# Weighting expert rows on leaving PSUM and adding them into the output by an accumulating indirect transfer, with no combine stage

### What does this kernel compute?

```python
h2 = rms_norm(x, norm2_g[l]) * (1 + scale2) + shift2
...
weights = jax.nn.softmax(top_logits, axis=-1) * group_p      # (tokens, 2)
gates = jnp.einsum('tk,tke->te', weights, jax.nn.one_hot(expert_ids, N_EXPERTS, dtype=f32))
y = jnp.zeros(h.shape, f32)
for e in range(N_EXPERTS):
    act = jax.nn.silu(h @ w_gate[e]) * (h @ w_up[e])         # width 512
    y = y + gates[:, e:e + 1] * (act @ w_down[e]).astype(f32)
...
x = x + gate2 * y
```

### Which lines change?

The unused slots get tokens as well, and the slot's weight (`gate`, zero for an unused slot) is kept by slot. The result of a tile is multiplied by `gate` and `mod` as it leaves PSUM, and GpSimd issues one indirect transfer for the tile that adds its 128 rows to those of the output. `x1` is stored into the output in the first place. The combine stage, `y_dram`, its zeros and the reload of `x1` are gone; `y` has one buffer where it had two.

```diff
@@ attention: zeros of y_dram
-                pool.memset(blank[:, :], 0.0).then_inc(s_blank, 1)
-                with pool.Fori(MINT, MAXT) as t:
-                    pool.dma_start(a["y_dram"][ds(t * P, P), :], blank[:, :]).then_inc(s_bl, 16)
@@ output projection
-                    sp.dma_start(a["x1_dram"][ds(i * P, P), :], x1[:, :]).then_inc(s_st, 16)
+                    sp.dma_start(out[ds(i * P, P), :], x1[:, :]).then_inc(s_st, 16)
@@ routing, DVE: wts is now computed before this; then for both choices n
+                        v.then(dve.tensor_tensor(at_tile[:, n, :, 1], at_tile[:, n, :, 0],
+                                                 over(wts[:, n], 2, [P, NT, TS]), ALU.mult))
...
+                    v.then(dve.tensor_scalar(past[:, :], nt_[:, :], 1.0, None, ALU.is_equal))
...
+                    v.did(dve.tensor_tensor(pad_tile[:, :, :], over(f32_[:, :], 1, [P, NE, TS]),
+                                            over(pad_t[:, :], 2, [P, NE, TS]), ALU.is_equal))
+                    v.then(dve.tensor_tensor(pad_lane[:, :, :], over(f128[:, :], 1, [P, NE, P]),
+                                             over(pad_l[:, :], 2, [P, NE, P]), ALU.is_equal))
+                    v.then(dve.tensor_scalar(pad_tile[:, :, :], pad_tile[:, :, :], tokf[:, 0:1], None, ALU.mult))
+                    dve.nop().then_inc(s_pad, 1)
+
                     dve.wait_ge(s_tab, 1)
-                    dve.tensor_copy(tok[:, :], ps[:, 2, 0:TS])
+                    v.did(dve.tensor_copy(tok[:, :], ps[:, 2, 0:TS]))
+                    v.then(dve.tensor_copy(gate[:, :], ps[:, 2, TS:2 * TS]))
+                    dve.wait_ge(s_back, 1)
+                    v.then(dve.tensor_tensor(back[:, :], ps[:, 3, 0:TS], tok[:, :], ALU.add))
@@ routing, PE
+                    pe.wait_ge(s_pad, 1)
+                    for e in range(NE):
+                        last = pe.matmul(ps[:, 3, 0:TS], pad_lane[:, e], pad_tile[:, e], start=(e == 0), stop=(e == NE - 1))
+                    last.then_inc(s_back, 1)
@@ tile loop, GpSimd
-                    with pool.Fori(1, end_t + 2) as t:
-                        pool.wait_ge(s_xt, t)
-                        fetch(t)
+                    def add_back(t):
+                        pool.wait_ge(s_y, 2 * t + 3)
+                        pool.tensor_copy(to[:, :], back[:, ds(t, 1)]).then_inc(s_to, 1)
+                        wait_alone(pool, s_to, t + 1)
+                        pool.indirect_dma_start(out, bass.IndirectOffsetOnAxis(to[:, :], 0), y[:, :], None,
+                                                compute_op=ALU.add).then_inc(s_yst, 16)
+
+                    def y_free(t):
+                        pool.wait_ge(s_yst, t * 16 + 16)
+                        pool.nop().then_inc(s_free, 1)
+
+                    pool.nop().then_inc(s_free, 1)
+                    for t in (1, 2):
+                        pool.wait_ge(s_xt, t)
+                        fetch(t)
+                    add_back(0)
+                    with pool.Fori(3, end_t + 2) as t:
+                        pool.wait_ge(s_xt, t)
+                        fetch(t)
+                        y_free(t - 3)
+                        add_back(t - 2)
+                    y_free(end_t - 1)
+                    add_back(end_t)
+                    wait_alone(pool, s_yst, end_t * 16 + 16)
@@ tile loop, ScalarE: store(t) of the tile to y_dram
-                        act.dma_start(a["y_dram"][ds(t * P, P), :], y[:, t % 2]).then_inc(s_yst, 16)
@@ tile loop, DVE: y_out(t)
-                        dve.wait_ge(s_yst, t * 16 + 1)
+                        dve.wait_ge(s_free, t + 1)
...
-                            dve.tensor_tensor(one(y[:, t % 2])[:, cols], ps[:, 2 + b], c["mod"][:, 3, cols],
-                                              ALU.mult).then_inc(s_y, 1)
+                            dve.scalar_tensor_tensor(y[:, cols], ps[:, 2 + b], gate[:, ds(t, 1)],
+                                                     c["mod"][:, 3, cols], ALU.mult, ALU.mult).then_inc(s_y, 1)
@@ combine stage, taken out: 16 gathers, 16 additions, 8 stores
-                            pool.indirect_dma_start(yy[:, i % YB], None, a["y_dram"],
-                                                    bass.IndirectOffsetOnAxis(slot[:, n, i:i + 1], 0)
-                                                    ).then_inc(y_sem[i % YB], 16)
...
-                        dve.scalar_tensor_tensor(r_, y1[:, i % YB], wts[:, 0, i:i + 1], r_, ALU.mult,
-                                                 ALU.add).then_inc(s_done, 1)
```

More of the change, by code:

```diff
@@ L839, in attention @@
         acc = sb("acc", [P, HALF])
-        blank = sb("blank", [P, D])
         brow = sb("brow2", [1, HALF])
@@ L848, in attention @@
         s_acc, s_ada, s_adae, s_v, s_pool = (sem(f"a_{n}") for n in ("acc", "ada", "adae", "v", "pool"))
-        s_blank, s_bl = sem("a_blank"), sem("a_bl")
         s_ab, s_lf, s_cum, s_cs, s_sq0 = (sem(f"a_{n}") for n in ("ab", "lf", "cum", "cs", "sq0"))
@@ L901, in _ @@
             def _(pool):
-                pool.memset(blank[:, :], 0.0).then_inc(s_blank, 1)
-                pool.wait_ge(s_blank, 1)
-                with pool.Fori(MINT, MAXT) as t:
-                    pool.dma_start(a["y_dram"][ds(t * P, P), :], blank[:, :]).then_inc(s_bl, 16)
                 v = Steps(pool, s_pool)
@@ L923, in _ @@
                     half(h)
-                pool.wait_ge(s_bl, 16 * (MAXT - MINT))
             @block.scalar
@@ L1258, in project_out @@
         x3 = a["x"].rearrange("b s d -> (b s) d")
+        out = a["out"].rearrange("b s d -> (b s) d")
         with nc.Block() as block:
@@ L1469, in sem @@
             return m.enter_context(nc.semaphore(name))
-        slot = sb("slot", [P, 2, NT], I32)
-        wts = sb("wts", [P, 2, NT])
+        back = sb("back", [P, TS], I32)
+        gate = sb("gate", [P, TS])
         raw = [sb("raw_g", [P, KD, F]), sb("raw_u", [P, KD, F]), sb("raw_d", [P, KF, D])]
@@ L1488, in experts @@
         LEAD = 2 * CH
-        x1 = a["x1_dram"].rearrange("(j t p) d -> j p t d", t=NT // 2, p=P)
-        def x1_half(part):
-            return raw[part][:, :, :].rearrange("p k n -> p (k n)").rearrange("p (t d) -> p t d", d=D)
+        out = a["out"].rearrange("b s d -> (b s) d")
         def chunk(t, j):
@@ L1524, in experts @@
             tokf = rb("tokf", [P, NT])
+            slot = rb("slot", [P, 2, NT], I32)
+            wts = rb("wts", [P, 2, NT])
             lanef, tilef = rb("lanef", [P, 2, NT]), rb("tilef", [P, 2, NT])
-            at_lane, at_tile = rb("at_lane", [P, 2, NT, P]), rb("at_tile", [P, 2, NT, TS])
+            at_lane, at_tile = rb("at_lane", [P, 2, NT, P]), rb("at_tile", [P, 2, NT, 2, TS])
+            pad_lane, pad_tile = rb("pad_lane", [P, NE, P]), rb("pad_tile", [P, NE, TS])
+            r0, pad_at, past = rb("r0", [P, NE]), rb("pad_at", [P, NE]), rb("past", [P, NE])
+            pad_i, pad_l, pad_t = rb("pad_i", [P, 3, NE], I32), rb("pad_l", [P, NE]), rb("pad_t", [P, NE])
             mx, sm, idx = rb("mx", [P, NT]), rb("sm", [P, NT]), rb("idx", [P, NT])
@@ L1537, in experts @@
             s_tables = r.enter_context(nc.semaphore("r_tables"))
-            s_v, s_po, s_ex, s_exd, s_tot, s_cnt, s_slot, s_tab, s_d4 = (
+            s_v, s_po, s_ex, s_exd, s_tot, s_cnt, s_slot, s_tab, s_d4, s_pad, s_back = (
                 r.enter_context(nc.semaphore(f"r_{n}")) for n in
-                ("v", "po", "ex", "exd", "tot", "cnt", "slot", "tab", "d4"))
+                ("v", "po", "ex", "exd", "tot", "cnt", "slot", "tab", "d4", "pad", "back"))
             L = c["lg"]
@@ L1643, in _ @@
                     v.did(dve.tensor_copy(rank[:, :], enf[:, :]))
-                    v.then(dve.tensor_scalar(exc[:, :], exc[:, :], float(P), None, ALU.mult))
-                    v.then(dve.tensor_tensor(rk[:, :, :], rk[:, :, :], over(exc[:, :], 1, [P, NT, NE]), ALU.add))
+                    v.did(dve.tensor_copy(r0[:, :], rk[:, 0]))
+                    v.then(dve.tensor_scalar(exq[:, :], exc[:, :], float(P), None, ALU.mult))
+                    v.then(dve.tensor_tensor(rk[:, :, :], rk[:, :, :], over(exq[:, :], 1, [P, NT, NE]), ALU.add))
+                    dve.wait_ge(s_ex, 2)
+                    v.then(dve.tensor_reduce(sm[:, :], d4[:, :, :], X, ALU.add))
+                    v.then(dve.reciprocal(sm[:, :], sm[:, :]))
+                    v.then(dve.tensor_scalar(t1[:, :], w1[:, :], 1.0, None, ALU.add))
+                    v.then(dve.reciprocal(t1[:, :], t1[:, :]))
+                    v.then(dve.tensor_tensor(wts[:, 0], t1[:, :], sm[:, :], ALU.mult))
+                    v.then(dve.tensor_tensor(wts[:, 1], wts[:, 0], w1[:, :], ALU.mult))
                     for n, o in enumerate((o1, o2)):
@@ L1658, in _ @@
                                                 over(lanef[:, n], 2, [P, NT, P]), ALU.is_equal))
-                        v.then(dve.tensor_tensor(at_tile[:, n], over(f32_[:, :], 1, [P, NT, TS]),
```

(58 more changed lines are left out.)

### What does the profiler show before the change?

How to read it: one execution, slowest core, us unless ns; L and a number is a source line. 1 busy time by engine, 2 the same in 40 slices (tenths; PEclk the granted TensorE clock), 3 DMA queues, 4 the chain that set the end, 5 groups by cost and what they waited for, 6 DMA issues and landing times. The chain is left out here.

```text
span 1541.1 us, 20725 instructions
## 1 busy us (share of the span) xinstructions
PE 1321.5 (86%) x6495; PEld 1062.9 (69%) x6496; DVE 876.1 (57%) x1183; ACT 579.0 (38%) x1100; POOL 209.0 (14%) x159
## 2 busy tenths in 40 slices
PE   5897989898937999999998789946999999999970
PEld 3364676757936778877786578835778888888750
DVE  3344878789762434443435444467765765557855
ACT  4113332323322354335434312116654644446620
POOL 0000000000014512442244000001000000000104
PEclk9998999999978999999998599957999999999985
DMA  9311111100016222112212122328996766666968
GB/s 339 72 28 28 28 28 27 27 0 0 1 47 241 76 76 75 54 27 68 75 54 110 30 76 88 122 93 282 368 356 223 274 231 246 246 237 245 360 230 327
DMA packets 120384, 212.47 MB, mean 138 GB/s; under 512 B 33152, under 2 KB 49560, under 8 KB 120352
## 3 DMA queue, kind: packets, MB, share of 16 engines
q1 hardware_dynamic: 107968, 166.96, 31.7%
q0 software_dynamic: 7920, 28.84, 5.0%
q10 hardware_dynamic: 4464, 16.25, 2.6%
HBM read 179.54 MB, written 32.51 MB: 138 GB/s over the span
## 5 line engine op out<-in xcount | busy, mean ns | idle before, releaser
L160 PE MATMUL ps<-wq,hT 128*128 128x192 f32 x1024 | 182.7, 333 | 14.2 <-ACT cols L933 8.4
L160 PEld LDWEIGHTS ps<-wq,hT 128*128 128x128 f32 x1024 | 167.8, 192 | 20.2 <-ACT cols L933 13.7
L1080 DVE TENSOR_TENSOR ps<-ps,causal 128x128 f32<-128x128 f32 x64 | 19.1, 299 | 193.0 <-PE ps L1125 190.1
L730 PE MATMUL ps<-cols,hT 128*128 128x256 f32 (+1 forms) x512 | 114.3, 381 | 7.6 <-ACT ug L468 7.6
L727 PE MATMUL ps<-hT,cols 128*128 128x512 f32 x256 | 117.3, 615 | 3.4 <-PEq L199 3.4
L730 PEld LDWEIGHTS ps<-cols,hT 128*128 128x128 f32 x512 | 96.1, 190 | 22.5 <-ACT ug L468 8.8
L1512 DVE TENSOR_TENSOR low_d<-raw_d,high_d 128x1024 fp32r<-128x1024 f32 x64 | 74.1, 1219 | 46.6 <-ACT high_d L1507 46.6
L727 PEld LDWEIGHTS ps<-hT,cols 128*128 128x128 f32 x256 | 49.6, 198 | 61.9 <-issue 61.9
L1507 ACT CAST high_d<-raw_d 128x1024 fp32r<-128x1024 f32 x64 | 62.3, 1046 | 72.1 <-issue 55.5
L914 POOL TENSOR_TENSOR wada<-wada,scol 128x4096 f32<-128x4096 f32 x8 | 56.1, 7017 | 239.9 <-PE ps L1161 219.2
L1512 DVE TENSOR_TENSOR low_g<-raw_g,high_g 128x1024 fp32r<-128x1024 f32 x64 | 74.1, 1219 | 23.0 <-ACT high_g L1507 18.7
(11 more groups left out here) (328 smaller groups left out, 2715.3 us busy)
## 6 DMA issues: line engine op xcount, KB each, us to landing
raw_g<-in_w_gate_dram SPq DMA_DIRECT2D x16, 2048.0 KB, 10.9
raw_u<-in_w_up_dram SPq DMA_DIRECT2D x16, 2048.0 KB, 11.3
raw_d<-in_w_down_dram SPq DMA_DIRECT2D x16, 2048.0 KB, 14.9
wada<-in_w_ada_dram SPq DMA_DIRECT2D x12, 2048.0 KB, 13.2
y_dram<-y ACTq DMA_DIRECT2D x23, 512.0 KB, 7.0
cols<-in_w_in_dram SPq DMA_DIRECT2D x16, 512.0 KB, 5.2
y_dram<-blank POOLq DMA_DIRECT2D x15, 512.0 KB, 11.6
wq<-in_w_in_dram SPq DMA_DIRECT2D x24, 256.0 KB, 4.2
```

What stands on the lines that cost most here:

```text
L160: last = pe.matmul(ps[:, bank, 0:3 * DH], c["hT"][:, k, i * P:(i + 1) * P], c["wq"][:, k].rearrange("p a d -> p (a d)"), start=(k == 0), s ...
L730: last = pe.matmul(out[:, 0:width], c["hT"][:, k, (u - 4) * P:(u - 3) * P], wv[:, k, 0:width], start=(k == 0), stop=(k == KD - 1))
L1080: v.then(dve.tensor_tensor(d, d, c["causal"][:, :], ALU.add))
```

### What were the times without the change?

| what | value |
|---|---|
| time, median of 3 runs | 1542.51 us (1542.43 to 1543.57) |
| span of the profiled execution | 1541.1 us |
| PE busy | 1321.5 us (86%) |
| DVE busy | 876.1 us (57%) |
| ACT busy | 579.0 us (38%) |
| POOL busy | 209.0 us (14%) |
| DMA | 212.47 MB, mean 138 GB/s |

### Did it help?

The kernel now needs 3.5% more time.

| | before | after |
|---|---|---|
| time, median of 4 runs | 1542.47 us | 1595.44 us (1594.49 to 1599.21) |
| ratio to before, 95% interval | 1 | 1.0348 (1.033 to 1.0366) |
| span of the profiled execution | 1541.1 us | 1593.1 us |

The change made the kernel slower by 53 us. From the page of the kernel after: its span, the busy time of the engines, and the clock granted to TensorE in 40 slices (in tenths of full speed).

The account below looks back on a forecast made before the run. TensorE was taken to bound the tile loop nearly without gaps, with a serial tail setting the end. Sum: 1542.5 - 32 (tail) + 8 (routing) + 66 (late fetch) - 8 (taken back) = 1576 us, range 1518 to 1640.

Parts of the forecast that it names:

- The tail: After the last scaling: gathers, additions and stores go, one accumulating transfer stays, landing in 7.5 us; 32 us gained.
- Routing: Ahead of the tile loop: a larger pad-table operation, some fifteen small ones and 16 more matmuls; about 8 us lost.
- The loop: GpSimd's fetch stands behind the previous tile's accumulating transfer, which waits for scaled y; about 3 us for 22 tiles, 66 us lost.
- the catching up: In the tile loop: earlier VectorE work and lighter transfers may take back part of the loss, say 8 us.
- The strongest other way: In the tile loop: lone gather lands in about 5 us, fetch meets its turn, 1519 us; chance of faster 0.27.

### Why was the prediction right in its direction and short in its size?

The main cause of the 53 us is the new order of the issues on GpSimd: the fetch of the next tile's rows stands behind the accumulating transfer of the previous result. With the fetch moved ahead of the wait and of that transfer, with the same transfers and the same buffers, the kernel took 1505.6 us (ratio to before 0.9756, 0.9713 to 0.98) instead of 1595.4 us. The change is a gain of 37 us that was turned into a loss by the place of one issue.

Point by point, for a forecast of 1576 us against 1595.4 us:

- **The tail.** Foretold: the combine stage of 41 us goes and one transfer stays, 32 us gained. Measured 29.7 us. The step was right, and 2 us were missing: the kernel ends 11.7 us after the last scaling, where 9.3 us were allowed. The landing is not what was too short: the last addition, with no weight load beside it, landed 6.2 us from its issue, and the forecast had given it the 7.5 us of a gather. What had no term is the end of the span, some 4.3 us after that landing.
- **Routing.** Foretold +8 us, measured +11.6 us. The mis-sized piece is the 16 new matmuls: the forecast priced each at a thirty-second of a row that says x32 and 7.20 us. That row stands for 16 matmuls of float32, each recorded twice. The new ones are as many, and they take as long, in the line below: 7.04 us and not 3.6 us, which is 3.4 of the 3.6 us that were missing.

```profile
1035.53 7.04 PE L1722 MATMUL ps<-pad_tile,pad_lane 128*128 128x32 f32 x32 [2.24 <-DVEq L1696]
```

- **The loop.** Foretold: the fetch now waits for the scaled result, and one buffer of rows hides nothing, so 3 us a tile, 66 us, less 8 us from work that catches up. The mechanism was right, and this is the term that was mis-sized: measured +83.4 us net. On average the turns are 22.2 us apart and were 18.5 us (24 turns, first to last). The forecast gave every tile the same 21.4 us between turns. In fact the tiles are of two kinds. In one of the first kind, beside the weight loads of a new expert, the scaling ended 10.2 us after the turn began (8.5 allowed), the fetch was issued 3.8 us later (3.4 allowed), and the next turn began 10.6 us after that (9.5 allowed): 24.7 us. This is so wherever two weight loads were issued in the 6 us ahead of the fetch (7 turns, 10.4 to 11.3 us from the fetch to the turn). In the second kind no weight load was issued in the 18 us ahead of the fetch, its rows were there within 5.2 us, and the turn waited for nothing (8 of the 21 turns whose fetch stands behind a result). The other six lay between the two kinds.
- **The loop as a sum.** The 83.4 us are 72.6 us in which TensorE's matmuls waited for `xg` (13 turns), and 18.5 us more of busy time for the same 1940 matmul records (448.5 against 430.0 us), less 7.7 us of other gaps, which shrank from 17.2 to 9.5 us. So the catching up that was put at 8 us did come, and what was missing is the rest: the waits were longer than allowed in the first kind of tile, and the forecast had no term for the clock. After a wait of 6.46 us the eight turns took 1.97 us instead of 1.03 us, at a granted clock of 0.50 (1.2 GHz), and the tile after them was 19.7 us long instead of 18.2 us with no wait in it.
- **What makes a place behind the addition dear.** With the fetch still waiting for the result but issued ahead of the addition, the kernel took 1531.5 us and its loop 463.1 us; with the wait gone as well 439.5 us. So of 91 us between the late order (the fetch behind both) and the early one (ahead of both), 67.5 us are the place behind the addition and 23.6 us the wait. The 23.6 us are rather too many: in that trace one fetch took 9.4 us to issue instead of 1 us, and its turn alone waited 10.8 us. From the end of the scaling to the issue of the fetch it is 3.8 us behind the addition and 1.2 us ahead of it; from the issue to the next turn 10.6 us and 8.2 us, in one tile of each that begins an expert. With a plain write in place of the addition (rows overwritten, not added) the late order took 1557.1 us: the reading and adding is 38 us of it. In the early order the same exchange gave 7 us. An addition is dear where somebody waits behind it.
- The Trainium skill, DMA: Bandwidth & Descriptors, Two DMAs through the same engine are not ordered, says that within one queue of one engine descriptors start in order, and that only the semaphore tells when data has landed. The 10.6 us behind the addition against 8.2 us ahead of it would fit a fetch that starts after the addition, but do not show it: the fetch behind the addition also comes later against the weight loads, and where no weight load was under way, a fetch behind an addition had its rows there within 5.2 us.
- **What was not foreseen.** The zeros for unused slots, 7.9 MB that GpSimd stored at the start of the attention stage, had no term in the forecast. Routing began 13.3 us earlier without them. With the zeros left in but written later, the kernel before took 1532.4 us (ratio 0.9924, 0.99 to 0.9949), about 12 us less, and its routing began 8.9 us earlier: written early, the zeros had held back the weights of an attention head (one load took 20.2 us to land, 7.4 us at most without them, and TensorE's matmuls waited 5.8 us for it). The other 4 us are within what the beginning of routing moves from trace to trace (1017.7 and 1012.5 us in two with the zeros written early). The forecast was thus saved from a larger miss: the loop and routing were under-priced by 29 us together, and 13 us of unseen gain covered part of it.
- **The strongest other way,** that a lone gather lands in 5 us and the fetch meets its turn, 1519 us, came in part: in 8 of 21 turns the late fetch had its rows there within 5.2 us and met its turn, in the other 13, all with a weight load issued shortly ahead, it did not. Over all tiles gathers landed in 7.9 us (median).

The kernel before with only the wait for the result added took 1584.2 us (ratio 1.0272, 1.0227 to 1.0317). So that wait is costly there without any addition, 38 us of loop, against 24 us in the changed kernel. In the traces a store of 512 KB to `y_dram` is issued 0.8 us ahead of the fetch there, and from issue to turn it takes 9.4 us instead of 8.2 us. The scaling also ends later in the same tiles, 11.2 us after the turn began instead of 9.4 us. The Trainium skill, DMA: Bandwidth & Descriptors, Issuing engines are not separate DMA queues, says that transfers from all issuing engines run on the same 16 DMA engines and interleave. Whether the store or the later scaling makes the 14 us was not tried; both stay arguments.

Of the 91 us between the loops of the late and the early order, 72.6 us are waits for `xg` and 23.9 us longer busy time of the same matmul records (448.5 against 424.6 us), less 5.4 us of other gaps. Left open: how much of the 67.5 us comes from the later issue, how much from the addition ahead in the queue and how much from meeting the weight loads, which no run took apart; and why the loop of the early order is 7.7 us shorter than that of the kernel before.

### What carries over to other kernels?

When a transfer is added to the queue of an engine that also issues prefetches, write down for each prefetch what now has to happen ahead of it: the event that frees its buffer, or a result that has nothing to do with it. Put the prefetch at the moment its buffer is free, and the store of an older result after it; the same transfers in that order were worth 90 us here. Account for what a change deletes far from its place, too: stores of zeros on an idle engine can delay the loads that a busy one waits for.

### What did the runs show of the hardware?

An accumulating indirect transfer of 128 rows of 4 KB takes GpSimd 1.60 us to issue and lands after 9.5 us (median, beside the weight loads); the same as a plain write takes 0.99 us and 7.9 us. The last one of each kernel, with no weight load beside it, landed after 6.2 us and 3.4 us. The first transfer out of `y` took longer to issue: 5.51 us against 1.60 us for the addition, 4.89 us against 0.99 us for the plain write. For the gather it is not so regular: its first issue took 2.1 us in most of the kernels and 1.0 us in two, and in the kernel where the fetch waited for `y` ahead of the addition four later ones took 4.8 to 9.4 us.

```profile
1094.47 5.51 POOL L1783 DMA_INDIRECT out_dram<-y,to  x1 [0.89 <-POOL to L1781]
```

A gather issued behind an addition had its rows in use 10.4 to 11.3 us after its issue where two loads of 2 MB were issued in the 6 us ahead of it, and within 5.2 us where none was issued in the 18 us ahead. After a pause of 6.46 us of TensorE, the eight turns ran at the lower clock (1.97 us instead of 1.03 us, granted clock 0.50), and in the stretch 1300 to 1400 us, where it never paused before the change, the granted clock stayed at 1.00. A float32 matmul of the routing stage appears as two records, so that a count of 32 stands for 16.
